# The forget stage's row of factors moved from ahead of x's parts to behind them

**Profile.** One profiled execution on the slowest core, in us unless ns is written; L12 is line 12 of the kernel. 1 busy time (PEld: TensorE's weight loads), 2 busy tenths in 40 slices (PEclk: granted clock), 3 DMA queues, 4 the chain that ended last, 5 costly groups with the idle time before them and its releaser, 6 DMA issues. The chain is left out here.

```text
span 2492.3 us, 34515 instructions
## 1 busy us (share of the span) xinstructions
PE 2400.0 (96%) x13763; PEld 2045.6 (82%) x13763; DVE 1751.6 (70%) x2036; ACT 1422.1 (57%) x1635; POOL 137.5 (6%) x177
## 2 busy tenths in 40 slices
PE   7999899999998999998999899999999999999998
PEld 6797699879777998777999788888888888888886
DVE  4456655544676555576544578898899889988988
ACT  5445544463454445433444457777777777777776
POOL 0102200010121000060000000000000000000000
PEclk9999999999999999899999889999999999999999
DMA  8342445533345555405556339999999999999997
GB/s 295 107 166 105 171 176 202 178 136 133 128 150 179 179 193 144 97 1 186 171 191 190 117 119 334 365 366 367 366 366 366 364 362 366 364 356 358 367 366 251
DMA packets 392783, 585.53 MB, mean 235 GB/s; under 512 B 21232, under 2 KB 286896, under 8 KB 392496
## 3 DMA queue, kind: packets, MB, share of 16 engines
q1 hardware_dynamic: 392624, 583.33, 69.1%
HBM read 579.09 MB, written 4.19 MB: 234 GB/s over the span
## 5 line engine op out<-in xcount | busy, mean ns | idle before, releaser
L3649 DVE TENSOR_TENSOR moe_low<-ring,moe_high 128x2048 fp32r<-128x2048 f32 x288 | 658.9, 2290 | 89.3 <-ACT moe_high L3605 85.4
L3605 ACT CAST moe_high<-ring 128x2048 fp32r<-128x2048 f32 x288 | 548.3, 1907 | 140.2 <-PE bank L3533 69.8
L3533 PE MATMUL bank<-moe_high,moe_xh 128*128 128x512 f32 x896 | 239.7, 389 | 1.0 <-PEq L714 1.0
L3533 PE MATMUL bank<-moe_low,moe_xh 128*128 128x512 f32 x896 | 239.9, 390 | 0.0
L3533 PE MATMUL bank<-moe_high,moe_xl 128*128 128x512 f32 x896 | 239.5, 389 | 0.0
L3533 PEld LDWEIGHTS bank<-moe_high,moe_xh 128*128 128x128 f32 x896 | 168.0, 188 | 36.0 <-issue 1.1
L3533 PEld LDWEIGHTS bank<-moe_high,moe_xl 128*128 128x128 f32 x896 | 168.2, 188 | 34.9
L3533 PEld LDWEIGHTS bank<-moe_low,moe_xh 128*128 128x128 f32 x896 | 168.2, 188 | 34.9
L2139 DVE TENSOR_TENSOR chain_low<-ring,chain_high 128x2048 fp32r<-128x2048 f32 x48 | 110.0, 2292 | 115.6 <-ACT chain_high L2112 115.6
L2112 ACT CAST chain_high<-ring 128x2048 fp32r<-128x2048 f32 x44 | 84.2, 1913 | 139.8 <-PE bank L2083 105.8
L3539 PE MATMUL bank<-moe_high,moe_hh 128*128 128x512 f32 x444 | 127.4, 408 | 0.6 <-DVE moe_hl L3684 0.6
(11 more groups left out here) (565 smaller groups left out, 4909.0 us busy)
## 6 DMA issues: line engine op xcount, KB each, us to landing
ring<-in_moe_w_gate SPq DMA_DIRECT2D x199, 512.0 KB, 6.2
ring<-in_moe_w_up SPq DMA_DIRECT2D x199, 512.0 KB, 8.1
ring<-in_moe_w_down SPq DMA_DIRECT2D x95, 1024.0 KB, 8.9
ring<-in_w_in SPq DMA_DIRECT2D x21, 2048.0 KB, 8.1
ring<-in_w_down SPq DMA_DIRECT2D x14, 2048.0 KB, 7.8
ring<-in_w_up SPq DMA_DIRECT2D x10, 2048.0 KB, 8.1
xT<-in_moe_w_down SPq DMA_DIRECT2D x17, 1024.0 KB, 8.2
xT<-in_moe_w_gate SPq DMA_DIRECT2D x31, 512.0 KB, 6.6
```

The lines of the kernel that those rows point to most:

```text
L3533: mm = pe.matmul(core.banks[i % 2][:], (xl if other_low else xh)[:, place(m), 4 * part + c, :], wt[:, c, :], start=(part == 0 and j == 0 a ...
L3605: act.copy(unit(high, u), ring.raw(u)).then_inc(s["weight_high"], 1)
L3649: dve.tensor_tensor(unit(low, u), ring.raw(u), unit(high, u), ALU.subtract)\
```

**Starting point.**

- time, median of 3 runs: 2497.95 us (2493.37 to 2499.77)
- the profiled execution's own time: 2493.99 us
- its span: 2492.3 us
- TensorE matmul busy: 2400.0 us, 96%
- TensorE weight load busy: 2045.6 us, 82%
- VectorE busy: 1751.6 us, 70%
- ScalarE busy: 1422.1 us, 57%
- mean granted TensorE clock: 0.985

**Task.**

```
def _layer(x, ...):
    h = _rmsnorm(x, g_mix)
    proj = h @ w_in
    ...
    x = x + y @ w_out
    h2 = _rmsnorm(x, g_mlp)
    x = x + jnp.square(jax.nn.relu(h2 @ w_up)) @ w_down
    return x

def swiglu(x, w_gate, w_up, w_down):
    return (jax.nn.silu(x @ w_gate) * (x @ w_up)) @ w_down
```

**Change tried.** The allocation of `thirds` (32 bytes a partition) goes from ahead of `angle_room`, the norm's rows, the band's rows, `upper_ring`, `x_high` and `x_low` to behind `x_low`. So all of these begin 32 bytes lower, and what is laid out behind them while they live stays where it was. When the ring and x's parts are given up, before the experts' stage, a room of 32 bytes is put ahead of that stage's buffers, so that they stay where they were too. No instruction is added or taken away.

```diff
     def weight_ring(self):
 
         with self.nc.sbuf_tensor("upper_ring", [P, SLOTS - KEPT, SLOT], F32) as ring, \
-                self.nc.sbuf_tensor("x_high", [P, KC, T], F32R) as high, self.nc.sbuf_tensor("x_low", [P, KC, T], F32R) as low:
-            self.upper_ring, self.xh, self.xl = ring[:], high[:], low[:]
+                self.nc.sbuf_tensor("x_high", [P, KC, T], F32R) as high, self.nc.sbuf_tensor("x_low", [P, KC, T], F32R) as low, \
+                self.nc.sbuf_tensor("thirds", [P, KC], F32R) as thirds:
+            self.upper_ring, self.xh, self.xl, self.thirds = ring[:], high[:], low[:], thirds[:]
             yield
...
         core.bias_there = core.sem("bias_there")
-        core.thirds = core.sbuf("thirds", [P, KC], F32R)
         core.angle_room = core.sbuf("angle_room", [P, 36])
...
     with ExitStack() as memory:
+        memory.enter_context(nc.sbuf_tensor("moe_left_room", [P, 8], F32))
         for name, shape in (("hh", [P, 2, 2, CAP]), ...
```

**Effect.** The edit cost 0.71% of the run time.

The kernel after takes 2514.6 us (median of 4 runs, 2513.16 to 2514.7), the kernel before beside it 2498.16 us: a ratio of 1.0071, with a 95% interval of 1.0056 to 1.0085. So the change makes the kernel 0.7% slower, about 16 us. The profiled executions have spans of 2511.4 and 2492.3 us, 19.1 us apart; the mean granted clock of TensorE is 0.984 against 0.985, so the clock is not what changed.

A forecast was written before the change was run, and what follows sets the result against it. The prediction took TensorE to bound the kernel ahead of the experts' stage. Half of a possible 5 us gain in the gated MLP, 2.5 us, was its only term, giving 2495.5 us, with a range of 2474 to 2509 us.

The forecast's parts named there:

- TensorE sets the pace ahead of the experts' stage: Ahead of the experts' stage, TensorE's matmuls stand back to back, so it was taken to bound the time there.
- the change acts only through the addresses of operands: No instruction altered; the change can act only through what a read or write costs at another address.
- the experts' stage keeps its time: The experts' stage was claimed to keep its addresses and its time.
- the step that failed: MLP and gated MLP, eight matmuls at 0.90 and 0.95 us: same distance, so distance alone does not choose the price.
- an even chance of a gain: Gated MLP's three products become cheap: 3 x 352 matmuls by 5 ns, 5 us; about even chance, half taken, 2.5 us.
- the likeliest case: Whole kernel at 2495.5 us, after taking 2.5 us for the gated MLP; chance 0.42 of within 0.3%.
- a way to a slower end: Plain MLPs' 3 x 512 matmuls and about 1,000 of the projections: 113 to 118 ns, 13 us; slower over 0.3%: 0.24.

**Why the prediction was wrong.**

The main cause: the change puts x 96 bytes below the weight parts modulo 512 where it lay 64 below, and at that distance TensorE no longer has the cheap step, 113 ns from one start to the next for a matmul of 256 columns. The 4,752 such matmuls with a part of x, and with them 672 of 512 columns, took 18.2 us longer in the trace, of 19.1 us in all. With x's address alone put back the time was that of the kernel before (a ratio of 0.9995), and with the weight parts alone moved 32 bytes, x untouched, the ratio was 1.0099. Neither operand's own address does it: x at its new address had cheap steps again once the weights moved with it.

- **Right:** TensorE sets the pace ahead of the experts' stage, and the change acts only through the addresses of operands. TensorE's matmuls were busy 22.3 us longer, and no other engine's busy time moved by more than 0.6 us.
- **Right:** the experts' stage keeps its time. All 19.1 us are lost when it starts, at 1510.3 us against 1491.2 in the profiled executions.
- **Wrong, the step that failed:** the prediction argued that "the distance alone thus does not choose the price; at most it shifts where the dearer one is paid", because two stages with one distance had steps of 113 and 118 ns. It took from that an even chance of a gain and put the likeliest case at 2495.5 us. The observation was right, the conclusion wrong. At a distance of 64 bytes both steps occur, in each of the four kernels that had it: 46 to 71% of the x matmuls of 256 columns that nothing delayed came at 114 ns or less. At 96, 32 and 0 bytes it was 0 to 4%, single steps without a cheap stretch, and the average was 118 to 120 ns. Of the distances tried, the one of 64 bytes alone lets a stage have the cheap step; something else decides whether it gets it.
- **Right in kind, too small in size:** the prediction named a way to a slower end, 113 ns steps going to 118 because reads of x collide with weight loads. The steps did go there; that a collision is the reason isn't shown. It was priced at 13 us and 2511 us, with about 2,500 matmuls in it. The trace counts 4,752 with x as an operand, of which 71% of the undelayed were at the cheap step, and some went to 120 ns. 0.71 x 4,752 is about 3,370 cheap ones. The measured 2514.6 us lies beyond the range that was given, which ended at 2509 us, short even of the 2511 us of that way.

The trace of before held a warning that wasn't read. In the experts' stage the matmuls of line L3128 have both operands at 416 modulo 512 bytes, a distance of 0, and they took the dear time, by the instructions of the tile `moe_pick` in the kernel before:

```profile
L3128 PE MATMUL bank<-moe_pick,moe_x_low x64: 283/283/283, 1672.1 to 2458.9; 128*128 128x256 f32 x64
```

Their step is 120 ns. When the weights of the MLPs were moved to distance 0 from x, the same form took the same 283 ns there, at minimum, median and maximum. So the trace of before had one form of matmul at two distances, and never the cheap step at one of them. It was a hint and no proof, since the experts' stage differs in other ways too.

**What to carry to other kernels.**

Where TensorE runs back to back, read the step from start to start of one form of matmul and sort it by the distance of the two operands' addresses, here taken modulo 512 bytes: 32 bytes were worth 0.7 to 1% of the kernel. When a layout change moves one operand of a product, move the other with it (here that left 0.15% of 0.7%), or expect every product of that pair to be priced anew. And when one distance shows two steps in a trace, don't conclude that the distance has no say: it may be the only one at which the cheaper step exists, as 64 bytes was among the four tried here.

**What the runs showed of the hardware.**

The distance modulo 512 between the streamed and the loaded operand changes the step of a matmul by up to 6%. With 256 columns and a loaded 128x128 piece it was 113 ns at best at 64 bytes, and on average 117 to 120 at 96, 117 to 118 at 32 and 120 at 0. The Trainium skill, "TensorE: Matmul & The Clock Gate", section "Step-by-step: what each phase is for", says that TensorE has "two independent SBUF read ports" and that loading the next weights takes no read bandwidth from the running matmul. Whether the two reads share anything was not measured here. As a rule on time, that the place of the two operands doesn't matter, it would not hold: the same loads and matmuls came 113 or 118 to 120 ns apart when only the distance between their operands changed. What inside the chip causes this isn't shown.

The best distance isn't the same for all widths. At 0 the products of 256 columns were dearest (120 ns) and those of 512 columns with the hidden values cheapest (227 ns; 229 to 230 at 64, 233 at 32). In the products of 512 columns the weights stream and the other operand is loaded, but that is not the reason: 768 products of 256 columns also stream the weights past x, and at 0 they were at 120.0 ns too.

At 64 bytes the step has two patterns that hold for long. The four traces at that distance have 128 unbroken stretches of 18 or more x matmuls of 256 columns; by averages over nine, 63 of them had the cheap step alone, 62 the dear one alone, and 3 both. So a stage changes over where other work or a delay breaks the stream, and seldom within it. In the kernel before, the starts in the gated MLP were 113, 113, 114 ns apart again and again, and then, after one delay, 117, 118, 118 or 119 ns apart for most of what was left of the stage. The timeline at that point:

```profile
1212.75 2.29 DVE L2139 TENSOR_TENSOR chain_ffn_low<-ring,chain_ffn_high 128x2048 fp32r<-128x2048 f32 x1 [1.86 <-ACT chain_ffn_high L2112]
...
1214.21 1.07 PE L2083 MATMUL bank<-x_low,chain_ffn_high 128*128 128x256 f32 x8
...
1215.09 1.00 PEld L2083 LDWEIGHTS bank<-x_high,chain_ffn_low 128*128 128x128 f32 x8
1215.11 1.19 PE L2083 MATMUL bank<-x_high,chain_ffn_low 128*128 128x256 f32 x8
...
1216.14 1.10 PE L2083 MATMUL bank<-x_high,chain_ffn_high 128*128 128x256 f32 x8
```

VectorE ended the low part of the weights at 1215.04 us, TensorE's load of it began at 1215.09, and the first matmul of that group stood 202 ns ahead of the second instead of 113. From there on eight took 0.94 us. That such a delay is what tips the pattern fits this place, but no run tested it. It would also fit the spread of executions: of ten of the changed kernel with x's address put back, six lay between 2490.1 and 2490.6 us, and the profiled one, with its long dear stretches, took 2498.4.
